# Attention rounds by key block in a hybrid decoder block: both key groups' scores, then both masks, and third buffers for down and input projection weights

### Which function is being tuned?

```python
mod = silu(c) @ ada_w + ada_b                      # six vectors: shifts, scales, gates
h = rms_norm(x, norm1_g) * (1 + sc1) + sh1
q, k, v, gb, gc, xs = split(h @ w_in + b_in)       # 512, 128, 128, 512, 512, 512 columns
y_attn = sliding_window_attention(rope(q), rope(k), v, sinks)  # 8 query heads, 2 key groups, window 128
y_conv = gc * causal_dwconv3(gb * xs, conv_w)
x = x + g1 * (concat(rms_norm(y_attn), rms_norm(y_conv)) @ w_o)
h = rms_norm(x, norm2_g) * (1 + sc2) + sh2
gate, val = split(h @ w_up)                        # 2816 columns each
x = x + g2 * ((silu(causal_dwconv3(gate) + b) * val) @ w_down)
out = rms_norm(x, final_norm_g)
```

### Which lines change?

- `NWI` and `NWD` go from 2 to 3: a third buffer for the input and the down projection weights. `ca_rep` gets no memory of its own and lies in the third down buffer; the cast of each of the first three down pieces waits for the last ada matmul.
- `att` has 15 rounds at a planned cost of 1.5, not 14 at 1.6.
- In stage 0 a unit is now a query block qb = u // 2 with a key block kb = u % 2 (0 previous, 1 current), for both key groups: two scores (groups 0 and 1, banks 5 and 6) and then two masks. Both banks must be free before the first score. The exps write tile `qb % 2 * 4 + 2 * kb + kg`.
- The unit of the later stages is a query block with a key group, as before; its PV matmuls need the exps of both rounds of its query block, so PV is now stage 2, and every later stage moves by one.

```diff
-NWI = 2
+NWI = 3
 NWU = 3
-NWD = 2
+NWD = 3
...
-    for t in range(14):
-        yield ("att", t), 1.6
+    for t in range(15):
+        yield ("att", t), 1.5
...
-        ca_rep = sb("ca_rep", [128, 8, 128], BF16)
+        ca_rep = wdn[2][:].rearrange("p j n -> p (j n)")[:, 0:1024].rearrange("p (k m) -> p k m", k=8)
...
-            elif kind == "dn" and i >= NWD:
+            elif kind == "dn" and i < NWD:
+                q.wait_ge(pe_ada, 24)
+            elif kind == "dn":
...
-        def kbs(c, u):
-            return ["cur"] if c == 0 and u < 2 else ["prev", "cur"]
-
-        def exps(c, u):
-
-            n = 16 * c + 2 * u
-            return n - min(n // 2, 2)
+        def kbs(c, qb):
+
+            return [1] if c == 0 and qb == 0 else [0, 1]
+
+        def exps(c, r):
+
+            return max(16 * c + 2 * r - 2, 0)
 
         def kv_src(c, qb, kb):
...
-                    for stage, u in skewed(8, 7)[t]:
+                    for stage, u in skewed(8, 8)[t]:
                         qb, g = divmod(u, 2)
-                        if stage == 0:
-                            q.wait_ge(dv_rope, 15 * c + 15)
+                        if stage == 0 and (c, u) != (0, 0):
+                            kb = u % 2
                             q.wait_ge(dv_v, 4 * c + 4)
-                            for ki, kb in enumerate(kbs(c, u)):
-                                bank, before = att_bank(c, ("sc", 2 * u + ki))
+                            places = [att_bank(c, ("sc", 2 * u + kg)) for kg in range(2)]
+                            for _, before in places:
                                 if before is not None:
                                     q.wait_ge(*before)
-                                ksl, kcol = kv_src(c, qb, kb)
-                                e.matmul(ps[bank][:, :], lhsT=kr[ksl][64 * g:64 * g + 64, kcol * 128:(kcol + 1) * 128],
-                                         rhs=qr[64 * g:64 * g + 64, :, qb * 128:(qb + 1) * 128], start=True, stop=False)
-                                e.matmul(ps[bank][:, :], lhsT=ident_b[:], rhs=maskb[0 if kb == "cur" else 1][:],
+                            ksl, kcol = kv_src(c, qb, kb)
+                            for kg in range(2):
+                                e.matmul(ps[places[kg][0]][:, :],
+                                         lhsT=kr[ksl][64 * kg:64 * kg + 64, kcol * 128:(kcol + 1) * 128],
+                                         rhs=qr[64 * kg:64 * kg + 64, :, qb * 128:(qb + 1) * 128], start=True,
+                                         stop=False)
+                            for kg in range(2):
+                                e.matmul(ps[places[kg][0]][:, :], lhsT=ident_b[:], rhs=maskb[1 - kb][:],
                                          start=False, stop=True).then_inc(pe_sc, 1)
-                        elif stage == 1:
-                            n = len(kbs(c, u))
-                            q.wait_ge(ac_exp, exps(c, u) + n)
+                        elif stage == 2:
+                            q.wait_ge(ac_exp, exps(c, 2 * qb + 2))
                             if u < 2:
                                 q.wait_ge(dv_rcv, c + 1)
                             else:
                                 q.wait_ge(dv_ya, 8 * c + u - 1)
                             po = ps[OB[g]][:, 0:260].rearrange("p (h d) -> p h d", h=4)
+                            kk = kbs(c, qb)
                             for i in range(4):
-                                for ki, kb in enumerate(kbs(c, u)):
+                                for kb in kk:
                                     vsl, vt = kv_src(c, qb, kb)
-                                    ins = e.matmul(po[:, i, :], lhsT=pT[(2 * u + ki) % 8][:, i * 128:(i + 1) * 128],
-                                                   rhs=Vaug[vsl][:, vt, g, :], start=ki == 0, stop=ki == n - 1)
+                                    ins = e.matmul(po[:, i, :], lhsT=pT[qb % 2 * 4 + 2 * kb + g][:, i * 128:(i + 1) * 128],
+                                                   rhs=Vaug[vsl][:, vt, g, :], start=kb == kk[0], stop=kb == 1)
                             ins.then_inc(pe_pv, 1)
-                        elif stage == 6 and g == 1:
+                        elif stage == 7 and g == 1:
                             bank, before = att_bank(c, ("yt", qb))
                             q.wait_ge(dv_yn, 4 * c + qb + 1)
                             q.wait_ge(*before)
...
-                    for stage, u in skewed(8, 7)[t]:
+                    for stage, u in skewed(8, 8)[t]:
                         qb, g = divmod(u, 2)
-                        if stage == 0:
-                            for ki in range(len(kbs(c, u))):
-                                bank, _ = att_bank(c, ("sc", 2 * u + ki))
-                                q.wait_ge(pe_sc, exps(c, u) + ki + 1)
-                                q.wait_ge(pe_pv, 8 * c + u - 3)
+                        if stage == 0 and (c, u) != (0, 0):
+                            for kg in range(2):
+                                q.wait_ge(pe_sc, exps(c, u) + kg + 1)
+                                q.wait_ge(pe_pv, 8 * c + 2 * qb - 2)
                                 q.wait_ge(pe_ss, c + 1)
-                                e.activation(out=pT[(2 * u + ki) % 8], in_=ps[bank][:, :], func=AF.Exp,
+                                bank, _ = att_bank(c, ("sc", 2 * u + kg))
+                                e.activation(out=pT[qb % 2 * 4 + 2 * (u % 2) + kg], in_=ps[bank][:, :], func=AF.Exp,
                                              scale=0.125).then_inc(ac_exp, 1)
-                        elif stage == 3 and g == 1:
+                        elif stage == 4 and g == 1:
                             q.wait_ge(dv_ya, 8 * c + u + 1)
                             square("at", c, qb, yat[qb % 2][:], 512)
-                        elif stage == 6 and g == 1:
+                        elif stage == 7 and g == 1:
                             bank, _ = att_bank(c, ("yt", qb))
                             q.wait_ge(pe_yt, 4 * c + qb + 1)
                             e.activation(out=yTa[:, :, qb * 128:(qb + 1) * 128],
...
-                        if stage == 2:
+                        if stage == 3:
...
-                        elif stage == 5 and g == 1:
+                        elif stage == 6 and g == 1:
...
-                    if t >= 4 and t % 2 == 0 and t <= 10:
-                        root("at", c, t // 2 - 2, 1.0 / 512)
+                    if t >= 5 and t % 2 == 1 and t <= 11:
+                        root("at", c, (t - 5) // 2, 1.0 / 512)
```

More of the change, by code:

```diff
@@ L396, in build_nc @@
                 sq_at["fn", c, t] = len(sq_at) + 1
-            elif kind == "att" and t >= 4 and t % 2 == 0 and t <= 10:
-                sq_at["at", c, t // 2 - 2] = len(sq_at) + 1
+            elif kind == "att" and t >= 5 and t % 2 == 1 and t <= 11:
+                sq_at["at", c, (t - 5) // 2] = len(sq_at) + 1
         def ring_loads(n, first, ring):
@@ L405, in xs @@
             return (4 * c + tt) % NX
-        def kbs(c, u):
-            return ["cur"] if c == 0 and u < 2 else ["prev", "cur"]
-        def exps(c, u):
-            n = 16 * c + 2 * u
-            return n - min(n // 2, 2)
+        def kbs(c, qb):
+            return [1] if c == 0 and qb == 0 else [0, 1]
+        def exps(c, r):
+            return max(16 * c + 2 * r - 2, 0)
         def kv_src(c, qb, kb):
-            if kb == "cur":
+            if kb == 1:
                 return c % 2, qb
@@ L424, in att_uses @@
             uses = []
-            for t in range(14):
-                for stage, u in skewed(8, 7)[t]:
-                    if stage == 6 and u % 2 == 1:
+            for t in range(15):
+                for stage, u in skewed(8, 8)[t]:
+                    if stage == 7 and u % 2 == 1:
                         uses.append(("yt", u // 2))
-                    elif stage == 0:
-                        uses.extend(("sc", 2 * u + ki) for ki in range(len(kbs(c, u))))
+                    elif stage == 0 and (c, u) != (0, 0):
+                        uses.extend(("sc", 2 * u + kg) for kg in range(2))
             return uses
@@ L771, in vector_program @@
             e.tensor_copy(out=ca_bf[:], in_=ca[:]).then_inc(dv_set, 1)
-            e.tensor_copy(out=ca_rep[:], in_=ca[:, :].unsqueeze(2).broadcast_to([128, 8, 128])).then_inc(dv_set, 1)
+            e.tensor_copy(out=ca_rep, in_=ca[:, :].unsqueeze(2).broadcast_to([128, 8, 128])).then_inc(dv_set, 1)
             q.wait_ge(d_small, 16 * SMALL)
```

### Where does the old version spend its time?

How to read it: one execution, slowest core, us unless ns; L and a number is a source line. 1 busy time by engine, 2 the same in 40 slices (tenths; PEclk the granted TensorE clock), 3 DMA queues, 4 the chain that set the end, 5 groups by cost and what they waited for, 6 DMA issues and landing times.

```text
span 3191.2 us, 48925 instructions; the slowest of 8 cores (3175.8 to 3191.2 us)
## 1 busy us (share of the span) xinstructions
PE 2900.2 (91%) x15321; PEld 1359.1 (43%) x15620; DVE 1712.3 (54%) x3595; ACT 1359.9 (43%) x2174; POOL 376.2 (12%) x788
## 2 busy tenths in 40 slices
PE   2567889999999999999999999999999999999996
PEld 1233334444444444444444444444444444444442
DVE  2634656465565646546564654656465454646453
ACT  3254434444544344454434435443443544344331
POOL 0010120201002020101102010110202011020101
PEclk9778999999999999999999999999999999999998
DMA  8967764444434444443543444344344434444334
GB/s 244 298 200 241 247 203 152 142 146 137 151 129 156 151 146 146 146 143 124 168 150 133 147 138 145 121 165 155 133 152 135 146 129 159 149 140 152 109 129 139
DMA packets 219340, 502.22 MB, mean 157 GB/s; under 512 B 16144, under 2 KB 125712, under 8 KB 215120
## 3 DMA queue, kind: packets, MB, share of 16 engines
q1 hardware_dynamic: 195120, 412.30, 39.8%
q0 software_dynamic: 23968, 86.78, 7.4%
HBM read 443.45 MB, written 55.57 MB: 156 GB/s over the span
## 4 chain that ended last, share of the span: by engine, by line
PE 78%; DMA 12%; issue 4%; ACT 3%; DVE 2%; SPq 1%; POOL 0%; DVEq 0%; ACTq 0%; another core or an unknown queue 0%; POOLq 0%
PE ps L610 17%; PE ps L621 16%; PE ps L641 15%; PE ps L521 14%; PE ps L592 7%; DMA sb_wdn<-wdn_bf 4%; DMA sb_wsu<-ws_bf 3%; PE ps L553 2%; PE ps L555 2%; PE ps L568 1%; PE ps L498 1%; DMA sb_fT<-ada_w 1%; DMA ws_bf<-sb_wsi 1%; DMA sb_wsi<-ws_bf 1%; DMA sb_fT<-w_o 1%
## 5 line engine op out<-in xcount | busy, mean ns | idle before, releaser
L610 PE MATMUL ps<-sb_hTf,sb_wsu 128*128 128x512 bf16 x2744 | 662.2, 383 | 49.6 <-DMA sb_wsu<-ws_bf 24.8
L641 PE MATMUL ps<-sb_wdn,sb_fT 128*128 128x512 bf16 x2742 | 667.8, 382 | 43.3 <-DMA sb_wdn<-wdn_bf 38.3
L621 PE MATMUL ps<-sb_hTf,sb_wsu 128*128 128x512 bf16 x2766 | 660.2, 380 | 2.9
L521 PE MATMUL ps<-sb_hTm,sb_wsi 128*128 128x512 bf16 x2123 | 504.5, 384 | 28.5 <-DMA sb_wsi<-ws_bf 14.4
L976 DVE SCALAR_TENSOR_TENSOR sb_a1b<-ps,sb_fcw,sb_a1b 128x511 f32<-128x511 f32 x352 | 263.1, 747 | 470.2 <-ACT sb_a1b L757 470.0
L610 PEld LDWEIGHTS ps<-sb_hTf,sb_wsu 128*128 128x128 bf16 x2816 | 270.1, 98 | 374.9 <-issue 78.0
L621 PEld LDWEIGHTS ps<-sb_hTf,sb_wsu 128*128 128x128 bf16 x2816 | 276.0, 98 | 333.8 <-issue 2.7
L641 PEld LDWEIGHTS ps<-sb_wdn,sb_fT 128*128 128x128 bf16 x2816 | 270.5, 98 | 338.8 <-issue 55.8
L757 ACT ACTIVATE sb_a1b<-ps,sb_fcb,sb_fcw 128x512 f32<-128x512 f32 x352 | 270.9, 769 | 242.4 <-PE ps L610 240.3
L656 ACT ACTIVATE sb_junk<-sb_xin 128x1024 bf16<-128x1024 f32 x192 | 202.1, 1053 | 385.3 <-DVE sb_xin L960 338.8
L521 PEld LDWEIGHTS ps<-sb_hTm,sb_wsi 128*128 128x128 bf16 x2176 | 214.1, 99 | 290.9 <-issue 41.7
(11 more groups left out here) (118 smaller groups left out, 2630.2 us busy)
## 6 DMA issues: line engine op xcount, KB each, us to landing
sb_wsu<-ws_bf SPq DMA_DIRECT2D x330, 512.0 KB, 3.5
sb_wdn<-wdn_bf SPq DMA_DIRECT2D x150, 512.0 KB, 3.9
sb_wsi<-ws_bf SPq DMA_DIRECT2D x135, 512.0 KB, 4.5
out<-sb_xin POOLq DMA_DIRECT2D x64, 512.0 KB, 3.8
sb_xin<-x POOLq DMA_DIRECT2D x52, 512.0 KB, 5.0
sb_xin<-w_up_l SPq DMA_DIRECT2D x22, 1024.0 KB, 8.1
sb_xin<-ada_w SPq DMA_DIRECT2D x12, 1024.0 KB, 10.4
sb_fT<-ada_w SPq DMA_DIRECT2D x12, 1024.0 KB, 11.8
```

Source lines behind the costliest of these rows:

```text
L521: ins = e.matmul(ps[bank][:, :], lhsT=wsi[piece % NWI][:, kc, a % 2 * 128:(a % 2 + 1) * 128], rhs=hTm[:, kc, :], start=kc == 0, stop=kc == 7)
L610: ins = e.matmul(ps[t % 2][:, :], lhsT=wsu[n % NWU][:, kc, 0:128], rhs=hTf[:, kc, :], start=kc == 0, stop=kc == 7)
L621: ins = e.matmul(ps[2 + j % 2][:, :], lhsT=wsu[n % NWU][:, kc, 128:256], rhs=hTf[:, kc, :], start=kc == 0, stop=kc == 7)
L641: ins = e.matmul(ps[tt][:, :], lhsT=fT[:, j, tt * 128:(tt + 1) * 128], rhs=wdn[w % NWD][:, j - DB[b][0], :], start=j == 0, stop=j == NJ - 1)
```

### How long did it take before?

| | |
|---|---|
| median of 3 runs | 3196.94 us (3192.48 to 3211.15) |
| the profiled execution | 3192.84 us |
| its span, slowest core (core 2) | 3191.2 us; other cores 3175.8 to 3190.6 us |
| mean granted TensorE clock, core 2 | 0.975 |
| PE busy | 2900.2 us (91%), 15321 matmuls |
| DVE, ACT, POOL busy | 1712.3, 1359.9, 376.2 us |
| DMA | 502.22 MB, mean 157 GB/s |

### What happened to the run time?

Faster: a run takes 3.3% less time than it did.

The changed kernel is faster. Compared on the same chip, its time over that of the kernel before is 0.9673, 95% interval [0.9629, 0.9717]; measured once more beside the experiments, on another chip, it is 0.9656 [0.9637, 0.9675]. Applied to the 3195.7 us that the kernel before took there (median of six), the first ratio means 3091 us, or 104 us less; 3105 was forecast.

What follows compares the result with a forecast made beforehand. PE's own stream was taken to bound the body, casts and transfers the start; savings of 34 + 35 + 5 + 16 = 90 us from 3192.8 gave 3103, written as 3105 for the runs' higher median; range 3080 to 3152.

Steps and rivals of the forecast that it cites:

- Second score, x: Attention rounds: time from first to second score of a pair, taken as 0.09 us, bounds 0.04 and 0.217.
- side by side at once: Rival for the attention score pairs: x = 0.04, 6 us more saved, 3099 us; chance 0.25.
- Attention term, 34 us: Fifteen attention stretches: paired scores and masks and later PV save 2.3 us each, 34 us in all.
- PV no longer waits for fresh exps: Attention rounds: PV, one round later, never waits for exps; scores wait about 0.2 us for them instead.
- squares, roots, scaling and transposes keep their distances: Attention's later stages: each moves one round with PV, keeping its distance; only 0.3 us a stretch lost to squares.
- Down weights, 38.3 - 3: Down matmuls from 480 us on: third buffer removes 38.3 us of waits, output projection gives back 3; 35 us saved.
- slow and not late: Rival for the down loads: their waits stay, 35 and 5 us less saved, 3145 us; chance 0.05.
- Clock, 5: PE pieces at 1.2 GHz following down waits: three such pieces go, 5 us saved, ends 0 and 8.
- Start, 16: First 480 us: input weights 8, up weights 4, casts 1, chunk 0's attention 3; 16 us saved, ends 3 and 24.
- The 4 us from up weights: Before 480 us, first up weights of the second chunk: about 4 of 6.6 us of waits go.
- Up weights in the body: Up matmuls from 480 us on: their DMA waits, 18.2 us before, stand at about 20.
- slower: Rival: longer down and input queues starve the up loads of each up phase; 3279 or 3220 us, chance 0.03.

Runs made afterwards that it cites:

- e5_samehalf: Changed kernel with both scores of a pair computed from partitions 0 to 63, so part of the attention output differs; one execution, 3118.5 us.
- e6_finshift: Kernel before with the last-norm rounds and their store laid two down rounds later, nothing else; ratio 1.0016 to the kernel before.
- e2_in3: Kernel before with the third buffer for input weights alone; ratio 0.9942 to the kernel before.
- e10_again: Changed kernel measured once more, unaltered, for comparison with later runs; ratio 0.9656 to the kernel before.
- e11_wufirst: Changed kernel with the third up load of chunk 1 sent ahead of the last cast's wait and 2.5 MB of transfers; ratio 0.9637 to the kernel before.
- e9_pairs: Changed kernel with planned costs putting two down rounds ahead of round 1 and each even round after it, one ahead of odd ones; 3076.4 and 3079.1 us.
- e12_both: Changed kernel with the edits of e9_pairs and e11_wufirst together; ratio 0.96 to the kernel before.
- e8_order: Changed kernel with other planned costs of the attention rounds, so two down rounds stand between rounds 0 and 1; ratio 0.9704 to the kernel before.

### Why was the prediction right, and where it was not?

The forecast was 90 us less; the runs gave 104. By the steps of the prediction:

- **Second score, x.** Taken as 0.09, "when its weights are in"; measured 0.005. The step that failed is this wait for the weight load. The profile records a score matmul at the start of its load and not at its end: 549.21 and 549.22 here, and 582.16 for both already in the earlier trace rows. Both loads of a pair lie within 0.10 us and both matmuls start in them, so 0.09 was a wait that no row had shown. Here the rival "side by side at once" was right, and my reason against it, that such a load had not been seen in the middle of another height's matmul, does not apply: the load is of the same height. e5_samehalf shows that the row halves are the condition. The Trainium skill ("TensorE: Matmul & The Clock Gate", Part 3) had about 4 ns for matmuls on different row groups, and the trace agrees with 5. Score to mask stayed 0.32 and mask to mask 0.22: the price of a change of height, 0.10, held. The loads show where it arises: the load of the first mask starts only 0.32 after the scores, while that of the second, of the same height as the one before it, goes ahead under it. The Trainium skill ("TensorEngine Tiling (Array Packing)", Key Properties) says that a change of the tiling mode drains TensorE; the trace agrees in that every change costs 0.10 here.
- **Attention term, 34 us.** It measured 31 (30.5 - 28.43, times 15), but by two errors that cancel. By my sum x = 0.005 makes 2.3 + 0.085 x 7 = 2.9 us a stretch, and x = 0.217 makes 1.4; the runs gave 2.07 and, in e5_samehalf, 0.4. What was missing, 0.8 to 1.0 in both, are waits: PE's idle time in a stretch of core 2 went up from 2.4 to 3.3 us (3.3 in e5_samehalf too). "PV no longer waits for fresh exps" is true of odd rounds' PV only: 28 waits, 9.9 us. The first round waits 1.55 us, more than the 1.2 of before, and in the other rounds the scores waited 0.13 at most (546.27 to 546.74, where PV takes 0.34), not about 0.2. And "squares, roots, scaling and transposes keep their distances" failed: that chain takes its fixed time while the rounds under it got shorter, so that the last transpose waits 0.4 us a stretch for VectorE (5.7 us). Round to round 2.29, forecast and measured, is such a cancellation too: 2.61 with a stall and 1.96 without.
- **Down weights, 38.3 - 3.** The wait is gone entirely, and of the 3 us for the output projection half at most came: it starts 1.22 after the transpose, of which the transposes and a down round fill 0.22 + 0.87, so 0.13 is left where 0.25 was forecast, and no row of a wait names it. The reason that I gave for the late loads, too little lead, was half of it: they were also slow, because a store of 512 KB was issued 0.1 us ahead (e6_finshift). Half of the rival "slow and not late" was therefore true, but two blocks of lead cover the slow load as well, so its waits did not stay.
- **The sum.** 90 was a sum of terms of which each wait was in one only, and this is why it came near although the parts do not add. With the measured sizes it is 31 + 37 + up to 12 + 20 to 28, an estimate of 88 to 108 around the 104; most of the 14 us that the forecast lacked lie in the clock and in the start. For the rounds alone the same terms would have given 34 + 3; they measured 53 to 67, since 28.5 us of down waits went with them.
- **Clock, 5.** Mis-sized: after 480 us the time at 1.2 GHz fell by 24 us on core 2 (15 to 31 on the four cores of its die), worth at most half of that, 12 us, since 1.2 is half of 2.4 GHz. The new rounds took more of it than the ring, in one execution each: alone they left 17 to 28 us of such time on these cores, the down ring alone 25 to 36, and the kernel before had 32 to 47.
- **Start, 16.** Mis-sized: 20 to 28 us to the stretch of chunk 2 over all undisturbed cores (with about 2 of chunk 1's own attention in it), 12 to 26 by e2_in3 for the input ring alone, for which I had counted 8. That it would lead only to the next cast was too cautious: all 14.4 us of waits went, only the wait for up weights grew, by 2 to 5 us, and the time at 1.2 GHz before 480 us fell from 119.5 to 95.6 us on core 2 (105.8 in the second profile). The 4 us from up weights failed outright: 6.6 became 8.5 (and 11.6 in e10_again), and e11_wufirst shows that with the third load early the fourth is late in its place.
- **Up weights in the body** stayed at 16.3 (about 20 forecast): the rival "slower" had no ground.

What stays open: how far the input ring alone gives more than the 14.4 us of its waits (12 to 26 measured, 17 at the stretch of chunk 2 over all cores; the share of the clock was read, not isolated), how much of e9_pairs is the place of the filler and how much its amount, and how much of e12_both is the early send.

### What carries over to other kernels?

Lay two matmuls of 64 rows that lie on different row halves next to each other: here the second was free, if nothing of another height stood between. Before shortening the work around a fixed chain (exps, squares and roots) ask which consumer sits directly behind its producer, and put the cover there: two filler rounds where fresh results are needed and one where not gave 0.5% here, while e8_order, with the cover ahead of the first round alone and less of it behind, gave nothing. e9_pairs also had more filler in the stretch, so try the amount as well as the place. And where several parts of a change attack one wait, sum by waits and not by parts.

### What was not expected of the hardware?

- A load of 512 KB issued some 0.1 us after a store of 512 KB landed 5.6 us after its issue (median of 13), against 3.5 (median of 14) with the store 3.7 us behind it; a store about 1.0 us behind it was already enough for 3.5.
- A matmul pair on different row halves: 5 ns apart in all 127 pairs of a core (3 to 6 ns), with no case in which they fell back to 0.217.
- The weights of a matmul of the same height are loaded under the one before it (two mask loads within 0.11 us, their matmuls 0.22 apart); at a change of height the load starts only with its own matmul, 0.32 after the scores.
- A late load that is sent earlier moves its wait to the next one, while 2.5 MB of others are under way (8.5 us at the third, 6.9 at the fourth).
